# Recurrent layer of a two-layer backbone: some centre taps, one sum and one exponential placed elsewhere

### What does this kernel compute?

```python
def rglru_mixer(h_ctx, h_lat, w_in, conv_w, conv_b, w_a, b_a, w_x, b_x, lam, w_out, need_ctx):
    def prep(hh):
        xb, g = jnp.split(hh @ w_in, 2, axis=-1)
        return _conv_centred(xb, conv_w, conv_b).astype(F32), g      # taps at -2, -1, 0 (centre), +1
    def coeffs(xb, d):                                               # d: forward, backward
        r = jax.nn.sigmoid(blockdiag(xb, w_a[d]) + b_a[d])
        ig = jax.nn.sigmoid(blockdiag(xb, w_x[d]) + b_x[d])
        log_a = -RG_C * r * jax.nn.softplus(-lam[d])
        a = jnp.exp(log_a)
        u = jnp.sqrt(-jnp.expm1(2.0 * log_a)) * (ig * xb)
        return a, u
    # h = a * h + u along the columns, once in each direction, latent from the context's last state
    def readout(hsum, g):
        return (hsum * jax.nn.silu(g)).astype(w_out.dtype) @ w_out
```

### What does the change do?

Four things. The third tile's centre tap (c == 2) is computed on VectorE as a whole, at the head of its taps, and the product gate_w of the first tile's forward direction goes ahead of it. The first tile's forward exponential stands between its two directions' gates on ScalarE. From the fourth tile on VectorE computes the first 512 of the 2304 columns of each centre tap, ScalarE the rest. Sum and product of the fourteenth tile (c - 1 = 13) move from GpSimd to VectorE, and TensorE does three and one early output blocks inside the last tile's gates where it did two and one.

```diff
+        CM = 512
+        r_cx, cx_had = v_ex, 8 * NH
@@ pool_rg
-                if 1 <= c < NCT - 1:
+                if 1 <= c < NCT - 2:
                     pool_sum(e, c - 1)
                     pool_gate(e, c - 1)
@@ pe_out1
-            for n in range(3, 8):
+            for n in range(4, 8):
                 pe_early(e, n)
@@ pe_gates
                     if c == NCT - 1 and axi == 0 and p == 3:
-                        for n in ((0, 1), (2,))[d]:
+                        for n in ((0, 1, 2), (3,))[d]:
                             pe_early(e, n)
@@ act_center
-            e.activation(out=RX[c % 3], in_=XL, func=AF.Identity, scale=cw2, bias=cb).then_inc(r_ct, 1)
+            e.activation(out=RX[c % 3][:, CM:NT], in_=XL[:, CM:NT], func=AF.Identity, scale=cw2, bias=cb).then_inc(r_ct, 1)
@@ new function
+        def act_exp(e, c, d):
+            i = 2 * c + d
+            e.wait_ge(r_th, i + 1)
+            e.activation(out=RA[i % 3], in_=RA[i % 3], func=AF.Exp, bias=clqv[:, c, d:d + 1], scale=clqv[:, c, d:d + 1]).then_inc(r_a, 1)
@@ act_rg
                 act_gates(e, c, 0)
                 if c == 0:
-                    act_center(e, 2)
+                    act_exp(e, c, 0)
                 act_gates(e, c, 1)
-                for d in range(2):
-                    i = 2 * c + d
-                    e.wait_ge(r_th, i + 1)
-                    e.activation(out=RA[i % 3], in_=RA[i % 3], func=AF.Exp, bias=clqv[:, c, d:d + 1], scale=clqv[:, c, d:d + 1]).then_inc(r_a, 1)
+                if c > 0:
+                    act_exp(e, c, 0)
+                act_exp(e, c, 1)
@@ conv_taps
             xc = RX[c % 3]
+            if c >= 3:
+                e.wait_ge(r_w, 2 * (c - 3) + 2)
+                if c >= 5:
+                    e.wait_ge(ld_xc, 16 * (c - 4))
+            cm = NT if c == 2 else CM
+            e.wait_ge(r_xl, c + 1)
+            if c > 2:
+                e.wait_ge(r_ct, c)
+            e.tensor_scalar(out=xc[:, 0:cm], in0=XL[:, 0:cm], scalar1=rgv[:, c, 2:3], scalar2=rgv[:, c, 4:5], op0=ALU.mult,
+                            op1=ALU.add).then_inc(r_cx, 1)
+            e.wait_ge(r_cx, cx_had + c - 1)
             for i, (tap, sh) in enumerate(((0, -2), (1, -1), (3, 1))):
-                if i == 0:
-                    e.wait_ge(r_ct, c + 1)
-                else:
+                if i > 0:
                     e.wait_ge(r_tl, 2 * c + i)
@@ new function
+        def dve_sum_early(e, c):
+            hb_, hf_ = RG[(2 * c + 1) % 4], RG[(2 * c) % 4]
+            e.wait_ge(r_h, 2 * c + 2)
+            e.wait_ge(r_sum, c)
+            e.tensor_tensor(out=hb_[:, 256:NT], in0=hb_[:, 256:NT], in1=hf_[:, 256:NT], op=ALU.add).then_inc(r_sum, 1)
+            e.wait_ge(r_sum, c + 1)
+            e.wait_ge(r_gt, c)
+            e.wait_ge(r_ev, g_unit(c) + 4)
+            e.tensor_tensor(out=RO[c % 3], in0=RO[c % 3], in1=hb_[:, 256:NT], op=ALU.mult).then_inc(r_gt, 1)
@@ dve_rg
                     scan_f(e, c - 1)
                     scan_b(e, c - 1)
+                if c == NCT - 2:
+                    dve_sum_early(e, c - 1)
                 if c >= NCT - 1:
                     dve_sum(e, c - 1, r_gt if c == NCT - 1 else r_last)
+                if c == 0:
+                    gate_w(e, c, 0)
                 if c + 2 < NCT:
                     conv_taps(e, c + 2)
                 if c < NCT:
-                    gate_w(e, c, 0)
+                    if c > 0:
+                        gate_w(e, c, 0)
                     gate_w(e, c, 1)
```

### What did one profiled run look like?

The page is one execution under the profiler, slowest core; times in us unless marked ns, Lnnn a source line. Parts: engine busy times, 40 slices in busy tenths (PEclk is TensorE's granted clock), DMA queues, the critical chain, the costliest instruction groups (busy, mean ns, idle before and its releaser), DMA issues.

```text
span 1800.8 us, 34262 instructions; the slowest of 8 cores (1782.4 to 1800.8 us)
## 1 busy us (share of the span) xinstructions
PE 1546.3 (86%) x9924; PEld 814.3 (45%) x9924; DVE 1514.9 (84%) x1960; ACT 1211.6 (67%) x1716; POOL 559.6 (31%) x744
## 2 busy tenths in 40 slices
PE   4699999799989999999978997877877777767987
PEld 1366655466545665556645443322332332322433
DVE  3968888788869989888887665499999999997986
ACT  2856566565657666676764333799999999998532
POOL 1224543345424455444432000122422422422000
PEclk8799999899999999999998998998999999988989
DMA  9534346753487545465448662332352352335256
GB/s 203 139 54 75 59 82 89 93 82 49 87 82 112 82 60 85 71 91 77 67 132 207 215 207 63 48 49 37 60 74 37 51 81 39 49 62 197 66 155 201
DMA packets 236174, 169.79 MB, mean 94 GB/s; under 512 B 175172, under 2 KB 208068, under 8 KB 234198
## 3 DMA queue, kind: packets, MB, share of 16 engines
q0 software_dynamic: 77216, 62.79, 25.9%
q1 hardware_dynamic: 155704, 96.41, 22.0%
q10 hardware_dynamic: 3072, 8.39, 1.5%
HBM read 164.20 MB, written 40.30 MB: 114 GB/s over the span
## 4 chain that ended last, share of the span: by engine, by line
PE 41%; issue 19%; DVE 16%; ACT 15%; DMA 5%; POOL 2%; DVEq 1%; ACTq 0%; SPq 0%; POOLq 0%
PE ps L857 19%; PE ps L732 6%; PE ps L780 6%; DVE arena L1923 4%; DVE arena L1917 3%; PE ps L880 3%; ACT arena L1319 2%; DMA arena<-x 2%; DVE arena L1889 2%; DVE arena L1666 2%; ACT arena L1435 2%; PE ps L1136 2%; DMA arena<-adaw 1%; POOL arena L552 1%; DMA arena<-hgw 1%
## 5 line engine op out<-in xcount | busy, mean ns | idle before, releaser
L857 PE MATMUL ps<-arena 128*128 128x512 bf16 (+1 forms) x2560 | 539.4, 361 | 30.4 <-DMA arena<-hgw 10.0
L857 PEld LDWEIGHTS ps<-arena 128*128 128x128 bf16 x2560 | 240.5, 98 | 267.3 <-issue 56.2
L552 POOL TENSOR_SCALAR arena<-arena,small 128x512 f32<-128x512 f32 (+1 forms) x160 | 200.2, 1254 | 302.3 <-ACT arena L1292 301.4
L1136 PE MATMUL ps<-arena 128*128 128x512 bf16 (+1 forms) x640 | 181.9, 409 | 73.0 <-ACT arena L1435 59.3
L1435 ACT ACTIVATE arena<-ps,rgvh 128x512 f32<-128x512 f32 (+1 forms) x320 | 181.1, 654 | 24.2 <-DVE arena L1889 15.0
L1292 ACT ACTIVATE arena<-ps 128x512 f32<-128x512 f32 (+1 forms) x160 | 85.8, 555 | 125.3 <-PE ps L857 125.1
L627 POOL TENSOR_TENSOR arena<-arena 128x2048 f32<-128x2048 f32 x14 | 65.9, 4710 | 323.9 <-DVE arena L1899 323.9
L1666 DVE SCALAR_TENSOR_TENSOR arena<-arena,small,ps 128x128 f32<-128x128 f32 x512 | 146.9, 341 | 14.5 <-PE ps L917 5.4
L1078 PE MATMUL ps<-arena 128*128 128x512 bf16 (+1 forms) x640 | 134.8, 372 | 28.0 <-DVE arena L1850 25.0
L572 POOL TENSOR_SCALAR arena<-arena,small 128x128 bf16<-128x128 f32 x352 | 126.2, 377 | 97.8 <-DVE arena L1666 51.6
L1136 PEld LDWEIGHTS ps<-arena 128*128 128x128 bf16 x640 | 55.3, 105 | 198.8 <-issue 190.5
(11 more groups left out here) (176 smaller groups left out, 3029.8 us busy)
## 6 DMA issues: line engine op xcount, KB each, us to landing
arena<-hgw POOLq DMA_DIRECT2D x32, 512.0 KB, 8.7
arena<-adaw POOLq DMA_DIRECT2D x12, 1024.0 KB, 15.2
arena<-x SPq DMA_DIRECT2D x4, 2048.0 KB, 32.2
arena<-rgw POOLq DMA_DIRECT2D x32, 256.0 KB, 9.2
arena<-x SPq DMA_DIRECT2D x16, 512.0 KB, 5.2
x<-arena SPq DMA_DIRECT2D x16, 512.0 KB, 3.0
arena<-x SPq DMA_DIRECT2D x64, 128.0 KB, 3.7
out<-arena ACTq DMA_DIRECT2D x64, 128.0 KB, 2.5
```

What stands on the lines that cost most here:

```text
L552: e.tensor_scalar(out=sv, in0=sv, scalar1=c1v[:, h:h + 1], scalar2=c0v[:, h:h + 1], op0=ALU.mult, op1=ALU.add).then_inc(g_FR, 1)
L857: mm = e.matmul(pj_bank(h, t)[:, 0:sz], lhsT=wq[:, kc, i * 128:(i + 1) * 128], rhs=hT0[:, kc, s0:s0 + sz], start=(kc == 0), stop=(kc == 7))
L1136: mm = e.matmul(PU[u % 3][:, 0:sz], lhsT=axb[hh % 2][:, (axi * 2 + d) * 2 + ic, ao * 128:(ao + 1) * 128], rhs=xcb[hh % 2][:, ic, s0:s0 + s ...
```

### How long did it take before?

| | |
|---|---|
| time, median of 3 runs | 1809.45 us (1807.74 to 1810.63) |
| the profiled execution | 1802.33 us, span 1800.8 us (slowest core; the others from 1782.4) |
| busy over the span | PE 86%, VectorE 84%, ScalarE 67%, GpSimd 31% |
| 1405 to 1580 us (recurrent layer), 175 us | VectorE 173.42, ScalarE 164.96, PE 138.31, GpSimd 57.97 busy |
| 1120 to 1200 us (its start), 80 us | VectorE 54.38, ScalarE 64.72, PE 63.73 |
| 1615 to 1655 us (near its end), 40 us | VectorE 27.75, ScalarE 31.48, PE 31.24 |

### What was predicted before the run?

VectorE was taken to set the recurrent layer's pace, with start-up and tail paced by ScalarE and TensorE. Start 5.2 plus tail 3.0 minus tiles 1.0 gave 7 us off 1809.45, so 1802.3 us, range 1797 to 1807.5.

### What happened to the run time?

The edit hardly moved the run time (-0.37%).

The changed kernel takes 1804.38 us (median of 8 runs), the one before 1810.28 us beside it; the ratio is 0.9963, 95% interval 0.9945 to 0.9981. That is 3 to 10 us faster; 7 us and 1802.3 us were forecast, with a range of 1797 to 1807.5 us.

What follows compares the result with a forecast made beforehand.

Steps and rivals of the forecast that it cites:

- its start: Start of the recurrent layer: 5.8 us off the chain to the first square root, taken as 5.2 us because of TensorE's first gate blocks.
- just in time: Start of the layer: VectorE, with the 2.4 us tap added and one 2.5 us product moved ahead, ready at about 1164.5.
- the tap of 512 columns: Thirteen steady-state tiles: about 0.75 us each on VectorE, filling 1.0 us of standing; net 0 to 0.1 us a tile, +1 in all.
- The strongest way to the other side: Steady state: GpSimd's multiply moves with the taps or its wait stays; 9.8 us paid against 8.2 gained, 1811 us; slower had 0.04.
- The tail: End of the layer: 14 matmuls leave TensorE's run of 200, 3.0 us, nearly all counting against VectorE's 4.89 us wait.
- the sum and product fit where VectorE idles: Tail: the fourteenth tile's sum and product, 4.8 us, fit VectorE's idle time and release the early output blocks sooner.

### Why was the prediction right in the main, and which terms were off?

**What made the kernel faster is its start.** ScalarE used to wait 4.80 us for the third tile's projection, then computed its whole centre tap (2.27 us), the second direction's gates, a table load, both exponentials, a table load and a root, and VectorE stood until that root. With one exponential and its load put into the wait, the centre tap given to VectorE, and one product moved ahead of VectorE's wait, the first product with a root starts 50.36 us after the layer's first tap instead of 55.45, and the first long scan 4.7 us earlier. With these three things alone put back, that scan was at 66.07 us (65.72 before, 61.01 after) and the lead was gone for the whole layer (fourteenth scan at 510.68; 510.32 before, 505.97 after). With the exponential alone put back, 3.7 of the 5.1 us were lost; with the product alone put back, 1.9 us. The centre tap was not put back alone; what the exponential leaves over, 1.4 us, is an estimate of its worth, less than its 2.27 us, as ScalarE then waits for TensorE's first gate block. The prediction took 5.2 us by this mechanism and that VectorE would be ready "just in time": it was ready 0.75 us early, and 4.7 us arrived at the scan. The missing 0.4 us is a wait of 0.48 us between the first root product and the product that follows it, where 0.10 us lay between the two before. It also stood with the exponential late, with the product late and with no columns on VectorE (0.46 us in each), but not with the start put back, and what it waits for stays open.

**That the tap of 512 columns would be all but free for VectorE in the steady state was right, for the reason given.** The product behind the taps reads two tensors from SBUF and stands until GpSimd's multiply has ended. With no columns on VectorE the pair of products took 6.04 us, with 512 it took 5.13, with 1024 it took 5.02; the period, over thirteen tiles, was 34.20, 34.22 and 34.65 us. About 1.0 us of VectorE's time was standing, the tap of 0.90 us fills it, and what exceeds it is paid. The price was put too low (0.75 for 0.90 us), which hardly mattered. The loss over the tiles was 0.35 us, not 1, and it is one wait, not thirteen small ones: 0.46 us instead of 0.10 between two products of the seventh tile, on every core. That wait is absent with no columns, but also with 512 columns and the start put back, so it is not the tap's price; its cause stays open. The strongest way to the other side, thirteen taps paid in full and 1811 us, did not come about because GpSimd starts from the end of the scan, 0.15 us after it, and does not move with the taps. The Trainium skill, "SBUF — State Buffer", section "Who interferes with whom", has a rule for this: a VectorE instruction with two SBUF inputs contends with a GpSimd instruction that reads SBUF, for a shared pair of ports that is an exclusive lock, and the order of issue decides who blocks; a VectorE instruction with at most one SBUF input, outside the 2-port modes, does not contend. The traces agree: the pair of products took 6.04 instead of 5.02 us behind the multiply, and the taps, which read one tensor from PSUM and one from SBUF, took 2.35 us beside a busy GpSimd and 2.35 us beside an idle one.

**The tail was the term that was mis-sized.** The prediction took one block of 14 matmuls out of the 200 that run at the end, at 3.0 us, and held that nearly all of it counts. TensorE's run shrank from 43.33 to 42.03 us only, since with one early block fewer in front it arrived 1.56 us too soon at banks which ScalarE had still to copy out; ScalarE begins those copies after its last roots. With the tail alone put back (the fourteenth tile's sum and product on GpSimd, two and one early blocks), the first eviction came 1.2 us later and the last instruction 0.6 us later. That the sum and product fit where VectorE idles was right: the fifteenth scan stayed where it was, 546.89 us, against 546.78 with both on GpSimd.

**A loss was not foreseen.** Of the 4.35 us of lead at the fourteenth scan, 3.6 are left at the fifteenth. That scan hangs on ScalarE and TensorE, not on VectorE: VectorE waits 8.9 us for ScalarE's root ahead of it, and it stands at 546.7 to 547.0 us on all eight cores although the fourteenth varies by 0.9 us between them. ScalarE's second gates of the fourteenth tile started 4.0 us earlier than before and their tanh 3.6, since one block more of ten came at TensorE's pace than before; TensorE's granted clock from 1425 to 1575 us was 0.90 on the profiled core and 0.93 on the same core before. With the tail put back 0.7 us was missing there as well, so it does not come from the tail's change. With no columns on VectorE only 0.2 of 4.2 us was missing, so about 0.5 us of it goes with the 512 columns. They go with a lower clock too: averaged over the cores, the median of the granted clock was 0.948 before, 0.947 with no columns, 0.941 with 512 and 0.939 with 1024, while TensorE's projection waited for the taps 25 to 26 us before, 27 with no columns, 37 to 39 in the changed kernel and 41 with 1024 (two cores each). The prediction had no term for TensorE here. Whether the clock alone explains the loss stays open.

Sum as forecast: 5.2 + 3.0 - 1.0 = 7.2 us. As measured in the layer: 4.7 at the first scan, minus 0.35 over the tiles, minus 0.75 before the fifteenth scan, plus 1.3 in TensorE's run, is 4.9 us at the first eviction; 0.7 us of it was lost again behind it, which was not traced. Against the kernel as a whole the measured ratio of 0.9963 allows 3 to 10 us, which covers the forecast 7 and the 4.2 of the timelines alike. So the mechanism of the start is borne out to 0.5 us, and that the whole time came so near the forecast is in part luck: the tail was put 1.7 us too high, the tiles' cost 0.65 too high, and the loss before the fifteenth scan was missing.

### What carries over to other kernels?

Where the pace-setting engine has no idle time, look at the mean of one instruction in each of its groups: the same operation at 3048 ns here and 2549 ns there is a wait that is booked as work, and up to that much new work, if the same wait does not hold it too, can go in front of it for nothing on that engine. It brings nothing by itself either, and an engine that waits for the delayed result may pay for it: here TensorE's granted clock went from 0.947 to 0.941 with it. An engine that is saturated for 450 us can still be led in 5 us earlier: look for what it waits for just before it becomes saturated, and move independent work of the engine that it waits for into that engine's own wait; then check that the first engine is ready by the new time as well. Work taken off the end of a run moves the next wait to the front, so look for who frees the buffers there before the whole piece is counted.

### What was not expected of the hardware?

A plain multiply-add of 512 columns from PSUM by two per-partition scalars took VectorE 0.79 us, 1024 columns 1.32, 2304 columns 2.68: about 1.05 ns a column and 0.25 us besides, where an addition of 512 columns with one tensor from PSUM took 0.69. The issue of a DMA by GpSimd, unlike its multiply, did not hold VectorE's two-tensor product: with no columns on VectorE only the first product of the pair stood, and 1.02 us in all. The other direction exists too: before the change one GpSimd sum near the end took 6.77 us instead of 4.55, where VectorE's product of 2.56 us had started 0.15 us ahead of it.
